# Mixture-of-experts stage: two-pass matmuls for four experts with few rows, interleaved with the other four

**Profiler page.** How to read it: one execution, slowest core, us unless ns; L and a number is a source line. 1 busy time by engine, 2 the same in 40 slices (tenths; PEclk the granted TensorE clock), 3 DMA queues, 4 the chain that set the end, 5 groups by cost and what they waited for, 6 DMA issues and landing times.

```text
span 1495.9 us, 18715 instructions
## 1 busy us (share of the span) xinstructions
PE 1483.2 (99%) x7374; PEld 1238.8 (83%) x7374; DVE 1207.5 (81%) x1176; ACT 956.4 (64%) x907; POOL 58.1 (4%) x93
## 2 busy tenths in 40 slices
PE   9999999999999999999999999999999999999997
PEld 8898888888888898888788888888888888888885
DVE  6797976644546787977799899998899989899897
ACT  6357634544445347634887778777787777877775
POOL 2000000000000000001002000000000000000100
PEclk9999999999999999999999999999999999999999
DMA  8554555454555544557799999999999999899991
GB/s 336 189 186 142 202 183 185 174 197 180 186 197 184 198 159 159 187 177 254 317 385 398 422 408 361 411 371 393 382 353 414 378 377 382 332 400 387 385 419 50
DMA packets 79837, 426.27 MB, mean 285 GB/s; under 512 B 9152, under 2 KB 9328, under 8 KB 45952
## 3 DMA queue, kind: packets, MB, share of 16 engines
q1 hardware_dynamic: 72864, 402.16, 69.8%
q0 software_dynamic: 6464, 22.25, 4.1%
q10 hardware_dynamic: 416, 0.60, 0.1%
HBM read 415.01 MB, written 9.97 MB: 284 GB/s over the span
## 4 chain that ended last, share of the span: by engine, by line
PE 97%; DMA 1%; DVE 1%; issue 0%; SPq 0%; ACT 0%; POOL 0%; DVEq 0%; POOLq 0%
PE ps L1223 32%; PE ps L761 21%; PE ps L1234 16%; PE ps L1060 8%; PE ps L738 5%; PE ps L749 4%; PE ps L1037 4%; PE ps L1199 1%; DMA late<-dense_dram 1%; PE ps L714 1%; DMA gw<-gate_w_dram 0%; PE ps L829 0%; PE ps L802 0%; PE ps L1148 0%; PE ps L1027 0%; PE ps L793 0%
## 5 line engine op out<-in xcount | busy, mean ns | idle before, releaser
L1685 DVE TENSOR_TENSOR w_lo<-raw_m,w_hi 128x2048 fp32r<-128x2048 f32 x113 | 257.7, 2288 | 111.0 <-ACT w_hi L1312 111.0
L1312 ACT CAST w_hi<-raw_m 128x2048 fp32r<-128x2048 f32 x113 | 214.6, 1907 | 126.0 <-PE ps L761 55.6
L1824 DVE TENSOR_TENSOR w_lo<-raw_m,w_hi 128x2048 fp32r<-128x2048 f32 x99 | 226.1, 2289 | 21.0 <-ACT w_hi L1385 20.8
L1824 DVE TENSOR_TENSOR w_lo<-late,w_hi 128x2048 fp32r<-128x2048 f32 x99 | 225.8, 2289 | 18.1 <-ACT w_hi L1385 17.7
L1385 ACT CAST w_hi<-raw_m 128x2048 fp32r<-128x2048 f32 x99 | 189.4, 1913 | 42.7 <-PE ps L1223 23.7
L1385 ACT CAST w_hi<-late 128x2048 fp32r<-128x2048 f32 x99 | 189.6, 1915 | 39.5 <-PE ps L1223 24.3
L1223 PE MATMUL ps<-w_hi,hT_hi 128*128 128x512 f32 x532 | 213.0, 400 | 0.6 <-issue 0.3
L1223 PE MATMUL ps<-w_hi,hT_lo 128*128 128x512 f32 x532 | 208.0, 391 | 0.0
L1223 PE MATMUL ps<-w_lo,hT_hi 128*128 128x512 f32 x532 | 207.6, 390 | 0.0
L761 PE MATMUL ps<-w_hi,hT_hi 128*128 128x512 f32 x464 | 183.2, 395 | 0.1
L761 PE MATMUL ps<-w_hi,hT_lo 128*128 128x512 f32 x464 | 180.9, 390 | 0.0
(11 more groups left out here) (383 smaller groups left out, 2641.4 us busy)
## 6 DMA issues: line engine op xcount, KB each, us to landing
late<-experts_dram SPq DMA_DIRECT2D x165, 1024.0 KB, 7.5
raw_m<-dense_dram SPq DMA_DIRECT2D x226, 512.0 KB, 4.1
raw_m<-experts_dram SPq DMA_DIRECT2D x99, 1024.0 KB, 7.5
bias<-b_in_dram POOLq DMA_DIRECT2D x26, 256.0 KB, 5.5
y_rows<-yrow POOLq DMA_DIRECT2D x7, 512.0 KB, 8.6
x_rows<-prow POOLq DMA_DIRECT2D x6, 512.0 KB, 8.3
late<-x_rows POOLq DMA_DIRECT2D x6, 512.0 KB, 7.1
late<-dense_dram SPq DMA_DIRECT2D x4, 512.0 KB, 10.2
```

Source lines behind the costliest of these rows:

```text
L1312: copy(w_hi[:, g % RS, :], slot_raw(g, False)).then_inc(hi_ready, 1)
L1685: tt(w_lo[:, g % RS, :], slot_raw(g, False), w_hi[:, g % RS, :], ALU.subtract)\
L1824: tt(lo_slot(m), slot_raw(m, True), hi_slot(m), ALU.subtract).then_inc(lo_ready, 1)
```

**Old kernel.**

| | before |
|---|---|
| time, median of 3 runs | 1498.85 us (1498.02 to 1499.11) |
| span of the profiled execution | 1495.9 us |
| PE busy | 1483.2 us (99%) |
| VectorE (DVE) busy | 1207.5 us (81%) |
| ScalarE (ACT) busy | 956.4 us (64%) |
| read from HBM | 415.01 MB |
| granted TensorE clock | 9 tenths or more in all 40 slices |

**Task.**

```python
def swiglu(x, w_gate, w_up, w_down):
    return (jax.nn.silu(x @ w_gate) * (x @ w_up)) @ w_down

def moe_swiglu(x, router_w, router_b, w_gate, w_up, w_down):
    logits = (xt @ router_w).astype(jnp.float32) + router_b.astype(jnp.float32)
    top_logit, top_e = lax.top_k(logits, TOP_K)          # TOP_K = 2 of 8
    gate = jax.nn.softmax(top_logit, axis=-1)
    ...                                                   # tokens sorted by expert, in blocks
    def block(args):
        tok, e = args
        return swiglu(x_pad[tok], w_gate[e], w_up[e], w_down[e])
    ...
    out = jnp.zeros((t + 1, d), x.dtype).at[rows_tok].add(y_rows * rows_g[:, None])[:t]
```

**Patch.** The eight experts get slots. Slots 0 and 7 keep experts 0 and 7; the six others are sorted by their number of rows, the four smallest in slots 1 to 4 ("light") and the two largest in slots 5 and 6. SyncE reads that order from memory and takes the address of each load from it. A light expert may have 64 rows in the first pass: the high parts of its rows are columns 0 to 63 of one stationary tile and their low parts columns 64 to 127. So a chunk takes eight matmuls of 512 columns, with `w_hi` and with `w_lo`, and the product of low by low comes with them. Rows 64 to 127 of the result are then copied by ScalarE to SBUF and added to rows 0 to 63 by one more matmul against a shifted identity, once for each slice of hidden columns and twice for the expert's output. More than 64 rows in a light expert or more than 128 in another lead to the second pass, which is as before. The list of chunks starts with six slices of slot 0, then alternates slices of light and heavy experts (in 13 places two light slices follow each other), and ends with seven heavy ones. The 264 chunks, their sizes and their split are the same, as are the two rings.

```diff
+    HEAVY, LIGHT = (0, 5, 6, 7), (1, 2, 3, 4)
+    LC = P // 2
+    Y_BASE = [LC * s + max(min(LC * s, LC), LC * s - LC * len(LIGHT)) for s in range(E - 1)]
+    Y_ROWS = Y_BASE[-1] + P
+    LEAD, TAIL = 6, 7
+    BETWEEN = ((0, 1, 3, 4, 6, 7, 9, 10),) * 3 + ((0, 2, 4, 6, 7, 9, 10),)
+
+    def steps(slots, lag):
+
+        out = []
+        for n in range(len(slots) * NF + lag):
+            step = [(slots[n // NF], "gu", n % NF, c) for c in range(2)] if n < len(slots) * NF else []
+            if n >= lag:
+                step.append((slots[(n - lag) // NF], "dn", (n - lag) % NF, 0))
+            out.append(step)
+        return out
+
+    hs, ls = steps(HEAVY, 1), steps(LIGHT, 2)
+    MS0, nh0 = sum(hs[:LEAD], []), LEAD
+    for n in range(len(LIGHT) * NF):
+        MS0 += ls[n]
+        if n % NF in BETWEEN[n // NF]:
+            MS0 += hs[nh0]
+            nh0 += 1
+    assert nh0 == len(HEAVY) * NF - TAIL
+    for n in range(TAIL + 1):
+        MS0 += hs[nh0 + n]
+        if n < 2:
+            MS0 += ls[len(LIGHT) * NF + n]
+    AT = {key: m for m, key in enumerate(MS0)}
...
+    for s in LIGHT:
+        for i in range(NF):
+            m = AT[s, "gu", i, 1]
+            SUM_AT[m + 2] = s, i
+            LT_AT[m + 5] = s, i
+        ROWSUM_AT[AT[s, "dn", NF - 1, 0] + 2] = s
+        LGATHER_AT[AT[s, "gu", 0, 0] - 2 if s == LIGHT[0] else AT[s - 1, "gu", NF - 1, 1] + 1] = s
...
+                    if pas == 0 and 0 < e < E - 1:
+                        if order is None:
+                            sp.wait_ge(order_ready, 1)
+                            order = [sp.value_load(order_i[0:1, r:r + 1], min_val=1, max_val=E - 2) for r in range(E - 2)]
+                        weights = experts_d[bass.ds(order[e - 1], 1), FF.index((kind, i, c))]
+                    else:
+                        weights = experts_d[e:e + 1, FF.index((kind, i, c))]
                     if pas or m >= RE:
                         sp.wait_ge(lo_ready, MOE_BASE + pas * NM + m - RE + 1)
                     elif m < RM:
                         sp.wait_ge(lo_ready, MOE_BASE + m - RM + 1)
                     else:
                         sp.wait_ge(merged_ready, L * NT)
-                    sp.dma_start(slot_raw(m, True), experts_d[e, FF.index((kind, i, c))])\
-                        .then_inc(moe_in[m % RE], 16)
...
+                if m in LT_AT:
+                    s, i = LT_AT[m]
+                    await_drained((0, s), f"sum{i}")
+                    b = claim((0, s), f"hT{i}")
+                    for k in range(2):
+                        ins = nc.tensor.transpose(ps[:, b, k * LC:(k + 1) * LC], hid_l[:, k * P:(k + 1) * P],
+                                                  ident[0:LC, 0:LC])
+                    done(ins, (0, s), f"hT{i}")
...
+                if m in ROWSUM_AT:
+                    s = ROWSUM_AT[m]
+                    for h in range(2):
+                        b = claim((0, s), "rowsum", h)
+                        done(mm(ps[:, b, :], down_rows[LC:P, :], ysb_lo[LC:P, 4 * h:4 * h + 4, :], start=False, stop=True,
+                                skip_group_check=True), (0, s), "rowsum", h)
+                if m in SUM_AT:
+                    s, i = SUM_AT[m]
+                    b = claim((0, s), f"sum{i}")
+                    done(mm(ps[:, b, :], down_rows[LC:P, :], low_rows[LC:P, :], start=False, stop=True,
+                            skip_group_check=True), (0, s), f"sum{i}")
+
...
+                    pe.wait_ge(lo_ready, MOE_BASE + m + 1)
+                    w = hi_slot(m), lo_slot(m)
+                    if kind == "gu":
+                        b = claim(l, f"gu{i}") if c == 0 else FILL[l, f"gu{i}", 0][0]
+                        for kk in range(4):
+                            k = 4 * c + kk
+                            if kk == (3 if m == 2 else 2):
+                                between(m)
+                            if s in LIGHT:
+                                for r in range(2):
+                                    ins = mm(ps[:, b, :], hT_hi[:, k, P:2 * P], w[r][:, kk * W:(kk + 1) * W],
+                                             start=(k == 0 and r == 0), stop=(k == KT - 1 and r == 1),
+                                             skip_group_check=True)
+                            else:
+                                for pa, (a, r) in enumerate(for_3):
+                                    ins = mm(ps[:, b, :], hT[a][:, k, 0:P], w[r][:, kk * W:(kk + 1) * W],
+                                             start=(k == 0 and pa == 0), stop=(k == KT - 1 and pa == 2))
+                        if c:
+                            done(ins, l, f"gu{i}")
+                    else:
+                        for h in range(2):
+                            b = claim(l, "acc", h) if i == 0 else FILL[l, "acc", h][0]
+                            for kk in range(2):
+                                cols_w = slice(kk * D + h * W, kk * D + (h + 1) * W)
+                                if s in LIGHT:
+                                    for r in range(2):
+                                        ins = mm(ps[:, b, :], y_light(s, i)[2][:, kk, :], w[r][:, cols_w],
+                                                 start=(i == 0 and kk == 0 and r == 0),
+                                                 stop=(i == NF - 1 and kk == 1 and r == 1), skip_group_check=True)
+                                else:
+                                    for pa, (a, r) in enumerate(for_3):
+                                        ins = mm(ps[:, b, :], y_heavy(s, i)[a][:, kk, :], w[r][:, cols_w],
+                                                 start=(i == 0 and kk == 0 and pa == 0),
+                                                 stop=(i == NF - 1 and kk == 1 and pa == 2))
+                            if i == NF - 1:
+                                done(ins, l, "acc", h)
+                            if h == 0:
+                                between(m)
...
+                    if m in SUM_AT:
+                        g, n = SUM_AT[m]
+                        b = await_full((0, g), f"sum{n}")
+                        if last_l:
+                            await_full((0, last_l[0]), f"hT{last_l[1]}")
+                        A(hid_l, ps[0:LC, b, 0:2 * P], ACT.Silu).then_inc(silu_ready, 1)
+                    if (kind, c) == ("gu", 1) and s in HEAVY:
+                        b = await_full(l, f"gu{i}")
+                        if last_h:
+                            await_full((0, last_h[0]), f"hT{last_h[1]}")
+                        A(hid_h, ps[:, b, 0:2 * P], ACT.Silu).then_inc(silu_ready, 1)
+                    elif (kind, c) == ("gu", 1):
+                        b = await_full(l, f"gu{i}")
+                        copy(low_rows[LC:P, :], ps[LC:P, b, :]).then_inc(drained[b], 1)
...
+            def order_experts():
+
+                b = FILL[1, "rank", 0][0]
+                counts = ps[:, b, 2 * E:3 * E]
+                mid = slice(1, E - 1)
+                note(V.tensor_copy(slot_of, iota0))
+                link(stt(load_key, counts, float(E), iota0, ALU.mult, ALU.add))
+                link(tt(meets, load_key[:, mid].unsqueeze(1).to_broadcast([P, 6, 6]),
+                        load_key[:, mid].unsqueeze(2).to_broadcast([P, 6, 6]), ALU.is_lt))
+                link(V.reduce_sum(order_f, meets, AX))
+                link(ts(slot_of[:, mid], order_f, 1.0, None, ALU.add))
+                link(tt(meets, slot_of[:, mid].unsqueeze(1).to_broadcast([P, 6, 6]),
+                        iota0[:, mid].unsqueeze(2).to_broadcast([P, 6, 6]), ALU.is_equal))
+                link(tt(meets, meets, iota0[:, mid].unsqueeze(1).to_broadcast([P, 6, 6]), ALU.mult))
+                link(V.reduce_sum(order_f, meets, AX))
+                V.tensor_copy(order_i, order_f).then_inc(order_ready, 1)
...
+                stt(load_all, is_light, float(P - LC), ps[:, b, 2 * E:3 * E], ALU.mult, ALU.add).then_inc(drained[b], 1)
...
+                    if m in SUM_AT:
+                        g, n = SUM_AT[m]
+                        b = await_full((0, g), f"sum{n}")
+                        nsl += 1
+                        dve.wait_ge(silu_ready, nsl)
+                        tt(hid_l, hid_l, ps[0:LC, b, 2 * P:4 * P], ALU.mult).then_inc(drained[b], 1)
+                    if (kind, c) == ("gu", 1) and s in HEAVY:
+                        b = await_full(l, f"gu{i}")
+                        nsl += 1
+                        dve.wait_ge(silu_ready, nsl)
+                        tt(hid_h, hid_h, ps[:, b, 2 * P:4 * P], ALU.mult).then_inc(drained[b], 1)
```

More of the change, by code:

```diff
@@ L157, in program, with last_scatters @@
     GBANKS = (0, 6, 7, 3)
[L158 to L172, removed]
+    def last_scatters(pas):
         for h, t, b in ((0, 0, 6), (0, 1, 7), (1, 0, 0), (1, 1, 1)):
@@ L175, in program @@
             nfill[b] += 1
+    fills((0, 0), "gather", GBANKS)
+    for m, (s, kind, i, c) in enumerate(MS0):
+        if (kind, c) == ("gu", 0):
```

(209 more changed lines are left out.)

369 lines of the change are left out of this document (241 added, 128 removed).

**Effect.** The edit saved 2.6% of the run time.

| | before | after |
|---|---|---|
| time, median | 1498.62 us (1498.02 to 1499.11, 4 runs) | 1459.44 us (1458.55 to 1460.99, 4 runs) |
| span of the profiled execution | 1495.9 us | 1456.9 us |
| PE busy | 1483.2 us | 1411.5 us |
| DVE busy | 1207.5 us | 1195.6 us |
| ACT busy | 956.4 us | 981.3 us |

The ratio is 0.9737, with a 95% interval of 0.9724 to 0.9751: 39.2 us less. The second pass does not run: the trace holds 264 splits of VectorE, one for each chunk of the first pass.

What follows compares the result with a forecast made beforehand. TensorE bound the kernel before; VectorE and the loads were to pace 225 interleaved chunks, saving 225 x (2.83 - 2.63) = 45 us, with start and end chunks staying at TensorE's pace: 1453 us, range 1437 to 1478.

Steps and rivals of the forecast that it cites:

- what holds the interleaved part: Expert stage, 225 interleaved chunks: VectorE and the weight loads set the pace, about 2.63 us each instead of 2.83, 45 us saved.
- what the change adds on TensorE: Expert stage: 52 summing matmuls add 12 us to TensorE, with copies on ScalarE, against 120 us of matmuls removed.
- a light chunk at 1.95 us: Light experts' chunks in the expert stage: each would need about 1.95 us of TensorE.
- 1 to 2 us for the start: Start: the expert order, a serial chain of small VectorE operations, may cost this; the smaller first gather returns about as much.
- The ends of the range: Whole kernel: 1478 us if loads only keep 390 GB/s, 1437 us if VectorE never waits.

**Why the total came out as predicted and its reason did not.**

**The total.** The forecast was 1453 us in a range of 1437 to 1478; measured were 1459.44 us. The direction, the range and the saving within 6 us hold (45 us predicted, 39.2 measured).

**The step that failed: what holds the interleaved part.** The prediction said that VectorE (2.54 us per chunk by its sum) and the weight loads (2.57 us) would take over from TensorE, at about 2.63 us per chunk in the part where light and heavy experts alternate. The mean pace was close: VectorE's splits of 2.281 us fill 350.9 us of the 400 us between 860 and 1260, or 154 chunks at 2.60 us. The cause was another. Between 960 and 1060 us, where TensorE never waits, a chunk takes 2.47 us, less than either of the two limits. With the loads of 222 chunks halved the kernel took 1461.4 us, with VectorE's subtraction halved 1451.2 us, with both 1449.0 us, against 1459.4 us. Freeing both at once gives 10 us, where at least 34 were expected if they held the pace. With the third pass of matmuls put back for the light experts the kernel took 1569.7 us, 110 us more, nearly all that 528 matmuls of 0.227 us cost (120 us). So TensorE sets the pace before and after; a DMA share of 1.01 and a VectorE share of 0.99 were near their ceilings but did not set the pace; VectorE's work cost 8 to 10 us, of which 5 us show as shorter waits at the changes of expert.

**The term that was mis-sized: what the change adds on TensorE.** The prediction put it at 52 sums x 0.227 = 12 us, so that 108 of the 120 us would be free, and put a light chunk at 1.95 us (its own terms give 1.91). By the traces the matmuls of a light slice, three chunks, take 24 x 0.227 = 5.45 us. The sum costs 0.67 us: 0.42 us in its place and 0.25 us in the twelve matmuls behind it, 2.97 instead of 2.72. The light transposes cost 0.49 us in the same way. In 13 of the 44 slices the sum stands between the two transposes, and all three cost 0.67 us together. So a light slice takes 6.61 us (31 times) or 6.12 us (13 times), 2.16 us per chunk in the mean, against 8.41 us for a heavy slice (1.36 + 0.22 + 4.11 + 2.72). That gives back about 86 us, not 108. The cost goes with each change from matmuls over 128 rows to a piece over 64 and back, not with the piece. When the sum was made to contract over 128 rows, in the kernel with loads and subtraction halved, a sum that stands apart took 0.23 us, the twelve matmuls behind it 2.72 us, and the kernel 13.6 us less (1435.4 against 1449.0), which is 31 x 0.44. The Trainium skill, TensorEngine Tiling (Array Packing), section Key Properties, says that "Changing tiling mode (not just tile) drains the TensorE"; the trace is in line with it, with about 0.25 us behind a 64-row piece, but no run here shows that a drain is what takes this time.

**The term that was left out: new waits of TensorE.** Between 736 and 1445 us it waits 32.8 us, where the kernel before waited 0.3 us. 11.3 us are the fetch of the last light expert's rows; placing their additions later took 6.8 us off the kernel. 13.7 us are the three changes of the heavy expert, where the transposes, ScalarE's and VectorE's halves go through one PSUM bank in turn, in line behind splits of 2.28 us. 3.5 us stand at the start behind the expert order and shift matrix. The prediction had 1 to 2 us for the start and none for the rest; it had looked at busy sums of each engine, which hold no order.

**The clock behind the waits.** In one change of the heavy expert TensorE waited 2.0 us, made two small transposes and waited 2.4 us more, both times for VectorE. The granted clock was 0.53 between 1080 and 1083 us, so it fell during the second wait, and 0.60 from 1083 to 1088, a mix of 1.2 and 2.4 GHz. Twelve light matmuls then took 4.56 us instead of 2.72. In the two other changes (4.13 and 4.40 us for twelve), behind the late wait (5.66 instead of 4.11 for eighteen) and behind the wait at the start (3.05 instead of 1.59 for seven) the same happened. The Trainium skill, TensorE: Matmul & The Clock Gate, section What's actually happening, lets the clock fall to half when the engine has been idle; by that the shortfall is the price of the wait before it, and the trace agrees with 1.4 to 1.8 us each time.

**The sum, as the traces give it.** Matmuls removed -120 us; sums +29 (44 x 0.67); transposes +4 (31 x 0.49, less the 44 x 0.25 of the kernel before); eight output sums +4; waits +33; slower clock about +8: together -42 us, against -39.2 measured. The remaining 3 us are not assigned.

**Where the number was luck.** The forecast cut a saving of 108 us to 45 by a limit that did not hold. The kernel's saving shrank to 39 us by dearer 64-row pieces and by waits, of which the forecast had 12 us and 1 to 2 us. That the two come out alike is luck. The ends of the range do not follow from the conditions named for them either: by the prediction's own terms loads at 390 GB/s give 2.77 us per chunk and 1485 us, not 1478, and VectorE without waits gives 2.54 us and 1433 us, not 1437.

**Main cause of the outcome.** The kernel is faster because a third of the light experts' matmuls is gone on the engine that sets the pace (putting them back costs 110 us), and it gains 39 instead of 120 us because about 37 us return as 64-row pieces on the same engine and about 41 us as new waits with the slow clock behind them. That the sums and the late fetch cost time was shown by a run each (13.6 and 6.8 us less); the rest of that split is read from the chain and the waits.

**What stays open.** Whether the changed kernel with whole loads and whole subtraction would gain from the 128-row sum wasn't run; VectorE at 0.99 and 421 GB/s leave it little room, so both may then become the limit that the prediction saw too early.

**What to carry to other kernels.**

When three engines stand at 0.9 or more, sums of busy time do not tell the engine that sets the pace; halve the work of the suspects, together as well as one by one, before a limit is believed. Price a small helper matmul with the matmuls behind it: one over 64 rows among 128-row ones cost 0.67 us where one over 128 rows with zeros cost 0.23. If pieces over 64 rows have to stay, put them side by side: a sum between two 64-row transposes made the three cost 0.67 us together, where apart they cost 0.67 and 0.49. Whoever interleaves streams should follow each late result to the in-order engine that must wait for it: one addition placed too early held VectorE for 12.5 us and TensorE for 11.3.

**What the hardware showed beyond that.**

A load stream from HBM by one core held 421 GB/s over 100 us (960 to 1060 us) at a DMA share of 1.01 with no engine waiting for a load. And the indirect fetch of rows took 4.14 us where the load queue had gone quiet (269 and 225 GB/s around 1400 us), 11.90 us beside running chunk loads.
